# A hybrid decoder layer on 8 cores: gated tiles ahead of the q tiles, convolution products on VectorE

**Profile.** The page is one execution under the profiler, slowest core; times in us unless marked ns, Lnnn a source line. Parts: engine busy times, 40 slices in busy tenths (PEclk is TensorE's granted clock), DMA queues, the critical chain, the costliest instruction groups (busy, mean ns, idle before and its releaser), DMA issues.

```text
span 579.2 us, 9235 instructions; the slowest of 8 cores (576.3 to 579.2 us)
## 1 busy us (share of the span) xinstructions
PE 544.4 (94%) x2948; PEld 372.1 (64%) x2948; DVE 470.4 (81%) x567; ACT 381.8 (66%) x465; POOL 150.2 (26%) x117
## 2 busy tenths in 40 slices
PE   6899999996997899999999999999999999999971
PEld 5888899993555566666666666666666666655740
DVE  0044548899988788999999999999999999898886
ACT  0145540313894888888888888888888888777770
POOL 0300046684000314321222222122322212222111
PEclk8999999998899799999999999999999999999987
DMA  8999999998999999999999999999999999999981
GB/s 217 322 304 319 341 327 332 342 338 319 311 345 348 312 321 332 335 345 342 346 319 343 341 341 339 347 322 339 340 333 341 339 336 336 332 338 338 306 208 52
DMA packets 28859, 185.15 MB, mean 320 GB/s; under 512 B 3234, under 2 KB 4328, under 8 KB 7424
## 3 DMA queue, kind: packets, MB, share of 16 engines
q1 hardware_dynamic: 28092, 183.52, 95.4%
q10 hardware_dynamic: 720, 1.04, 0.5%
HBM read 182.94 MB, written 1.62 MB: 319 GB/s over the span
## 4 chain that ended last, share of the span: by engine, by line
PE 67%; SPq 10%; DMA 9%; DVE 5%; issue 4%; ACT 3%; POOL 1%; DVEq 1%; ACTq 0%; POOLq 0%
PE psum L429 17%; PE psum L430 16%; PE psum L433 16%; PE psum L417 12%; SPq L394 8%; DMA sb_ring<-w_down 6%; DMA sb_ring<-w 3%; DVE sb_work L839 2%; POOL sb_late L1019 1%; DVE sb_w_lo L348 1%; ACT sb_w_hi L342 1%; PE psum L467 1%; PE psum L485 1%; DVE sb_bank_stats L876 1%; PE psum L450 1%
## 5 line engine op out<-in xcount | busy, mean ns | idle before, releaser
L348 DVE TENSOR_TENSOR sb_w_lo<-sb_ring,sb_w_hi 128x2048 fp32r<-128x2048 f32 (+2 forms) x153 | 334.4, 2205 | 29.1 <-ACT sb_w_hi L342 26.9
L342 ACT ACTIVATE sb_w_hi<-sb_ring 128x2048 fp32r<-128x2048 f32 (+2 forms) x153 | 277.9, 1822 | 61.5 <-PE psum L433 45.1
L429 PE MATMUL psum<-sb_w_hi,sb_mix_hi 128*70 128x512 f32 (+1 forms) x412 | 162.3, 396 | 1.6 <-ACT sb_w_hi L342 1.3
L430 PE MATMUL psum<-sb_w_hi,sb_mix_lo 128*70 128x512 f32 (+1 forms) x412 | 161.1, 393 | 0.0
L433 PE MATMUL psum<-sb_w_lo,sb_mix_hi 128*70 128x512 f32 (+1 forms) x412 | 110.7, 391 | 3.3 <-DVE sb_w_lo L348 3.3
L1032 POOL COPY sb_work<-sb_work 128x8 f32<-128x8 f32 (+1 forms) x44 | 49.5, 1154 | 234.2 <-ACT sb_work L726 234.2
L417 PE MATMUL psum<-sb_ring 128*128 128x100 f32 (+2 forms) x832 | 101.9, 283 | 5.5 <-DMA sb_ring<-w 5.5
L417 PEld LDWEIGHTS psum<-sb_ring 128*128 128x128 f32 x832 | 98.6, 193 | 11.3 <-issue 11.2
L433 PEld LDWEIGHTS psum<-sb_w_lo,sb_mix_hi 128*70 128x70 f32 x412 | 57.3, 141 | 41.8 <-issue 6.9
L429 PEld LDWEIGHTS psum<-sb_w_hi,sb_mix_hi 128*70 128x70 f32 x412 | 58.1, 141 | 39.2 <-issue 4.1
L430 PEld LDWEIGHTS psum<-sb_w_hi,sb_mix_lo 128*70 128x70 f32 x412 | 58.1, 141 | 36.1 <-issue 1.1
(11 more groups left out here) (109 smaller groups left out, 313.6 us busy)
## 6 DMA issues: line engine op xcount, KB each, us to landing
sb_ring<-w_up SPq DMA_DIRECT2D x86, 1024.0 KB, 19.3
sb_ring<-w_down SPq DMA_DIRECT2D x39, 1024.0 KB, 21.6
sb_ring<-w SPq DMA_DIRECT2D x25, 1024.0 KB, 25.2
sb_ring<-w_out SPq DMA_DIRECT2D x16, 1024.0 KB, 10.5
sb_ring<-w_down SPq DMA_DIRECT2D x4, 512.0 KB, 29.3
sb_ring<-w_down SPq DMA_DIRECT2D x8, 256.0 KB, 21.3
sb_ring<-x SPq DMA_DIRECT2D x4, 396.0 KB, 6.7
sb_ring<-ln SPq DMA_DIRECT2D x2, 560.0 KB
```

The costliest lines, as they stand in the source:

```text
L342: act.activation(w_hi[:, n % SPLITS, cols], ring[:, slot(n), cols], ACT.Copy).then_inc(hi_made, 1)
L348: dve.tensor_tensor(w_lo[:, n % SPLITS, cols], ring[:, slot(n), cols], w_hi[:, n % SPLITS, cols].bitcast(F32), ALU.subtract).then_inc(lo_m ...
L429: pe.matmul(out, hi, w, start=start, stop=False, skip_group_check=True)
L430: pe.matmul(out, lo, w, start=False, stop=False, skip_group_check=True)
```

**Timings so far.**

| what | value |
|---|---|
| median of 3 runs | 580.05 us |
| profiled execution, its own time | 580.74 us |
| its span (slowest core, 5) | 579.2 us |
| spans of the 8 cores | 576.3 to 579.2 us |
| TensorE (PE) busy | 544.4 us, 94% |
| VectorE (DVE) busy | 470.4 us, 81% |
| ScalarE (ACT) busy | 381.8 us, 66% |
| GpSimd (POOL) busy | 150.2 us, 26% |
| moved by DMA | 185.15 MB, mean 320 GB/s |
| chain that ended last | PE 67%, SyncE's queue 10%, DMA 9%, DVE 5% |

**Task.**

```python
proj = x @ w_in + b_in                       # columns: q | k | v | a, g
attn = attend_with_sinks(q, k, v, mask, sinks)        # window 128, 16 heads, 2 kv heads
c = causal_dwconv(conv_hist, a * sigmoid(g), conv_w, conv_b)   # 31 taps, 1024 channels
c = silu(layer_norm(c, conv_ln_g, conv_ln_b))
x = layer_norm(ALPHA * x + concat(attn, c) @ w_out + b_out)
h = causal_dwconv(ffn_hist, x @ ffn_w_up, ffn_conv_w, ffn_conv_b)   # 3 taps
x = layer_norm(ALPHA * x + (silu(hg) * hu) @ ffn_w_down)
```

**Change tried.** The order of the w_in tiles becomes k, v, the eight g and a pairs, then the q tiles, and the attention's slots move with the q tiles and into the first w_out chunks. The convolution's products are computed on VectorE. The convolution's norm is spread over the q tiles, its swish comes at the first w_out chunk, and the w_out chunks are taken in the order 0 to 3, 8 to 15, 4 to 7. The mixer's slot is refilled five chunks later in the stream. PSUM banks are dealt out anew, and some small loads are issued at other places.

```diff
-ACC_BANKS = (0, 1, 6, 7)
+ACC_BANKS = (4, 5, 6, 7)
+EARLY_AGAIN = 5
+ORDER = (*range(EARLY_AGAIN), SLOTS - 1, *range(EARLY_AGAIN, SLOTS - 1))
-STREAM = [("out", k) for k in range(KT)]
+EARLY = 4
+STREAM = [("out", k) for k in (*range(EARLY), *range(N_PAIRS, KT), *range(EARLY, N_PAIRS))]
-        TURN, WEIGH, SCORES, STAT, ROWS = 2, 3, 4, 2, 4
+        TURN, WEIGH, SCORES, STAT, ROWS = 2, 3, 0, 3, 4
-        K_TILE, V_TILE, Q0, GLU0 = 0, 1, 2, 2 + N_PAIRS
+        K_TILE, V_TILE, GLU0, Q0 = 0, 1, 2, 2 + 2 * CT
...
+        def place(n):
+            return n if n < SLOTS - 1 else ORDER[(n - (SLOTS - 1)) % SLOTS]
         def slot(n):
-            i = n % SLOTS
+            i = place(n)
...
             def slot_free(n):
                 if n < RAW_SLOTS:
                     sp.wait_ge(chunk_done, N_RAW - RAW_SLOTS + n + 1)
-                elif n < SLOTS:
+                elif n < SLOTS - 1:
                     sp.wait_ge(chunk_done, N_RAW)
                     sp.wait_ge(x_scaled_ready, KT)
-                    if slot(n) == MIXER_SLOT:
-                        sp.wait_ge(attn_out, N_PAIRS)
-                        sp.wait_ge(products_ready, len(PIECES) * CT)
-                        sp.wait_ge(stored, 16 * 4)
+                elif earlier(n):
+                    sp.wait_ge(*lo_made(earlier(n)[-1]))
                 else:
-                    sp.wait_ge(*lo_made(n - SLOTS))
+                    sp.wait_ge(attn_out, N_PAIRS)
+                    sp.wait_ge(conv_done, CT)
+                    sp.wait_ge(stored, 16 * 4)
...
 TensorE
+            for i in range(2 * CT):
+                tile(GLU0 + i, for_glu, GLU_W)
...
             for j in range(N_PAIRS):
                 tile(Q0 + j, own, PAD_W)
+                if j == 1:
                     pe.wait_ge(channels_summed, 1)
                     pe.matmul(mean_of(PAD_W), mean_c[:, :], channel_sum[:, 0, :], start=True, stop=True).then_inc(mean_done, 1)
                 attention(j)
+                if j == 3:
                     pe.wait_ge(channels_summed, 2)
                     pe.matmul(var_of(PAD_W), mean_c[:, :], channel_sum[:, 1, :], start=True, stop=True).then_inc(var_done, 1)
-            for i in range(2 * CT):
-                tile(GLU0 + i, for_glu, GLU_W)
-                attention(N_PAIRS + i)
+            attention(N_PAIRS)
+            residual(x_scaled)
+            for n, (_, k) in enumerate(STREAM[:KT]):
...
+                by_rows(n, mix_hi[:, k, :], mix_lo[:, k, :], n == KT - 1)
+                attention(N_PAIRS + 1 + n)
...
 ScalarE
+            for i in range(CT):
+                gate(i)
...
+            for j in range(N_PAIRS):
+                if j == 2:
+                    conv_square()
+                q_out(j)
                 attention(j)
+                if j == 3:
+                    next_table(0, ACT.Sqrt)
+                    conv_deviation()
+                    next_table(1, ACT.Exp)
+                if j >= N_PAIRS - SPLITS:
+                    split_hi(act, j - (N_PAIRS - SPLITS))
+            attention(N_PAIRS)
...
+                if now == 0:
+                    conv_swish(0)
+                    conv_swish(1)
+                if now < N_PAIRS:
+                    attention(N_PAIRS + 1 + now)
...
 VectorE
+            def conv_products(i):
+                for n, (first, count, start) in enumerate(PIECES):
+                    if i:
+                        dve.wait_ge(conv_summed, len(PIECES) * (i - 1) + n + 1)
+                    rows = bass.AP(tensor=ring, offset=GLU_AT + i * G_COLS + start, ap=[[SLOTS * CHUNK, P], [1, count], [1, TAPS]])
+                    w = par[:, PARAM_AT["conv_w"] + i * TAPS:PARAM_AT["conv_w"] + (i + 1) * TAPS]
+                    dve.tensor_tensor(products[:, first:first + count, :], rows,
+                                      w.unsqueeze(1).broadcast_to([P, count, TAPS]), ALU.mult).then_inc(products_ready, 1)
...
             for i in range(CT):
                 glu_rows(i)
+                dve.wait_ge(glu_ready, i + 1)
+                conv_products(i)
+                conv_rows(i)
             sum_channels(0, conv[:, :, :])
+            for slot_of in range(1, N_PAIRS + 1):
+                if slot_of == 2:
+                    conv_centre()
+                if slot_of == 3:
+                    dve.wait_ge(squared, 1)
+                    sum_channels(1, square[:, :, :])
+                if slot_of == 4:
+                    conv_scale()
+                attention(slot_of)
+                if slot_of >= N_PAIRS - SPLITS + 1:
+                    low(slot_of - (N_PAIRS - SPLITS + 1))
...
 GpSimd
-            for i in range(CT):
-                pool.wait_ge(glu_ready, i + 1)
-                for n, (first, count, start) in enumerate(PIECES):
...
-                    pool.tensor_tensor(products[:, first:first + count, :], rows,
-                                       w.unsqueeze(1).broadcast_to([P, count, TAPS]), ALU.mult).then_inc(products_ready, 1)
```

More of the change, by code:

```diff
@@ L229, in mean_of @@
         def mean_of(w):
-            return psum[:, STAT, 0:w]
+            return psum[:, STAT, P:P + w]
         def var_of(w):
-            return psum[:, STAT, P:P + w]
+            return psum[:, STAT, 2 * P:2 * P + w]
         def pcol(name, i=0):
@@ L282, in evacuated @@
                 return v_ready, 1
-            if t < GLU0:
+            if t >= Q0:
                 return q_ready, t - Q0 + 1
@@ L289, in raw_slot, with earlier @@
             return c % RAW_SLOTS
+        def place(n):
+            return n if n < SLOTS - 1 else ORDER[(n - (SLOTS - 1)) % SLOTS]
         def slot(n):
-            i = n % SLOTS
+            i = place(n)
             return (N_RAW + i) % RAW_SLOTS if i < RAW_SLOTS else i
+        def earlier(n):
+            return [m for m in range(n) if place(m) == place(n)]
         def raw_loaded(c):
@@ L306, in loaded @@
             raw = len(range(s, N_RAW, RAW_SLOTS)) - (s == 0) if s < RAW_SLOTS else 0
-            return w_loaded[s], 16 * (raw + n // SLOTS + 1)
+            return w_loaded[s], 16 * (raw + len(earlier(n)) + 1)
         ln2 = [ring[0:OWN, slot(len(STREAM) + i), :] for i in range(2)]
@@ L365, in _ @@
                 if c == 2:
+                    sp.dma_start(conv_hist, dram["conv_hist"]).then_inc(conv_loaded, 16)
+                if c == 5:
                     sp.dma_start(mask[:, :], dram["mask"]).then_inc(att_loaded, 16)
@@ L368, in _ @@
                     sp.dma_start(v_tok[:, 2, :], dram["v_hist"]).then_inc(att_loaded, 16)
-                if c == 5:
-                    sp.dma_start(conv_hist, dram["conv_hist"]).then_inc(conv_loaded, 16)
                 if c == 16:
@@ L482, in weigh @@
                     pe.wait_ge(attn_out, j)
+                else:
+                    pe.wait_ge(std_ready, 1)
                 for kv in range(N_KV):
@@ L516, in attention @@
                     scores(slot - 1)
-            for j in range(N_PAIRS):
-                tile(Q0 + j, own, PAD_W)
-                if j == 0:
+            for i in range(2 * CT):
+                tile(GLU0 + i, for_glu, GLU_W)
+                if i == 1:
                     pe.wait_ge(par_loaded, 16)
-                    pe.wait_ge(att_loaded, 16 * 3)
                     pe.wait_ge(v_ready, 1)
@@ L526, in _ @@
                     pe.transpose(psum[0:OWN, TURN, P:2 * P], vT[:, WINDOW:XW], ident[:, :]).then_inc(v_turned, 1)
-                attention(j)
-            for i in range(2 * CT):
-                tile(GLU0 + i, for_glu, GLU_W)
-                attention(N_PAIRS + i)
[L533 to L538, removed]
+            for j in range(N_PAIRS):
+                tile(Q0 + j, own, PAD_W)
+                if j == 1:
                     pe.wait_ge(channels_summed, 1)
                     pe.matmul(mean_of(PAD_W), mean_c[:, :], channel_sum[:, 0, :], start=True, stop=True).then_inc(mean_done, 1)
-                if n == 5:
+                attention(j)
+                if j == 3:
                     pe.wait_ge(channels_summed, 2)
                     pe.matmul(var_of(PAD_W), mean_c[:, :], channel_sum[:, 1, :], start=True, stop=True).then_inc(var_done, 1)
-                if n < N_PAIRS:
-                    pe.wait_ge(attn_out, n + 1)
-                else:
-                    pe.wait_ge(mix_ready, (n - N_PAIRS) // 4 + 1)
-                by_rows(n, mix_hi[:, n, :], mix_lo[:, n, :], n == KT - 1)
+            pe.wait_ge(q_ready, N_PAIRS)
+            attention(N_PAIRS)
+            pe.wait_ge(x_scaled_ready, KT)
+            residual(x_scaled)
+            for n, (_, k) in enumerate(STREAM[:KT]):
+                if k < N_PAIRS:
+                    pe.wait_ge(attn_out, k + 1)
+                else:
+                    pe.wait_ge(mix_ready, (k - N_PAIRS) // 4 + 1)
+                by_rows(n, mix_hi[:, k, :], mix_lo[:, k, :], n == KT - 1)
+                attention(N_PAIRS + 1 + n)
             keep_clock(IDLE_NORM)
@@ L640, in conv_square @@
```

(47 more changed lines are left out.)

**Predicted.** The prediction took DMA to bound the end, with TensorE 94% busy; an earlier TensorE would regain about 3 us of idle DMA time, the rest of its lead becoming waits for weights, giving 577.0 us, range 573.5 to 581.0.

**After the run.** Change in run time: +1.7%.

| | before | after |
|---|---|---|
| median time | 580.33 us (4 runs, 579.95 to 580.69) | 590.77 us (4 runs, 590.24 to 591.49) |
| ratio | | 1.0166, 95% interval 1.0138 to 1.0194 |
| span profiled (slowest core) | 579.2 us | 588.8 us |
| DMA queues' shares of the span, summed | 96.3% | 95.0% |
| first w_out product starts | 128.33 us | 142.62 us |

The kernel is slower by 10.4 us. Several experiments ran on chips where the kernel before was often disturbed on one die or the other, so beside each time stands a second measure, "by the cores": the median span of all cores whose granted clock was above 0.955, less the same for the kernel before on the same chip. For the change itself that is 585.4 - 577.4 = +8.0 us, the first from 32 cores and the second from the 8 of one execution.

A forecast was written before the change was run, and what follows sets the result against it.

The forecast's parts named there:

- The end belongs to the DMA, and an early or late TensorE counts only by the DMA time it saves or wastes.: Whole kernel: the chain of waits goes back over w_down transfers; idle DMA to save is 2.6 us, by bytes 4.5 us.
- In the gated tiles TensorE sets the pace, the products fit on VectorE, and a stall behind GpSimd goes.: Gated tiles: VectorE needs 6.2 us a channel tile, products 2.4 us of it, against TensorE's 7.2 us for two weight tiles.
- The last weight tile ends near 130 us in place of 138.: End of the w_in tiles: with gated tiles before q tiles, the last one ends near 130 us in place of 138.
- 5 to 8 us earlier: After w_out: TensorE enters the first layer norm some 5 to 8 us earlier than before the change.
- The q tiles cost 40 to 46 us with the attention.: q tiles, now last of the w_in tiles: about 40 to 46 us together with the attention.
- The norm is finished by then, so w_out runs without its stalls, and DMA regains 3 us.: w_out chunks: no convolution norm stalls, slots keep coming free, and DMA regains most of its idle time, about 3 us.
- The strongest way to the other side: q tiles: VectorE lags, TensorE's tiles end near 145 us, DMA idles about 5 us more: 585 us; slower given 0.14.

**Why the prediction was wrong.**

The forecast was 577.0 us, and 590.77 us were measured. The main cause of the slowdown is the convolution's norm, which the change spreads over the q tiles, between the attention's steps: with the norm, its swish and the w_out order put back, and all the rest of the change kept, the kernel took 578.8 and 580.0 us against 580.3 us before. Those runs are of different chips; on one chip the median span of the cores with a granted clock above 0.955 was 575.7 us in that kernel and 575.45 us in the kernel before.

Point by point:

- **The end belongs to the DMA, and an early or late TensorE counts only by the DMA time it saves or wastes.** This held. The bytes are the same, and idle DMA time grew from 21.4 to 29.4 us while the span grew by 9.6 us. It also bounded the gain at a few microseconds from the start, while a TensorE that comes late wastes DMA time without such a bound: it reached the first layer norm 10.7 us late, and 8.0 us of DMA time were lost.
- **In the gated tiles TensorE sets the pace, the products fit on VectorE, and a stall behind GpSimd goes.** The first two held. The last 14 gated tiles took 50.2 us, 3.6 us each, with no wait. The three products of a channel tile took 2.56 us where 2.4 us were estimated. With the products back on GpSimd nothing was gained. But there was no stall of TensorE to remove: in the kernel before, eight gated tiles took 28.77 us, also 3.6 us each, and TensorE was busy for all 43.38 us from 84.92 to 128.3 us.
- **The last weight tile ends near 130 us in place of 138.** The first number came out by luck, the second was misread. With the norm taken out of the q tiles TensorE was through with them at 121.7 us; the norm's waits and the low clock, which the forecast had at nothing, brought it to 130. The last tile of the kernel after starts its last product at 130.3 us, but that of the kernel before did so at 126.5 us, not at 138. The tiles' line (shortest/median/longest ns, first to last start), before and after:

```profile
L417 PE MATMUL psum<-sb_ring x832: 244/275/668, 6.9 to 126.5; 128*128 128x100 f32 x103, 128*128 128x96 f32 x51, 128*128 128x198 f32 x13
```

```profile
L429 PE MATMUL psum<-sb_ring x832: 248/275/528, 7.0 to 130.3; 128*128 128x100 f32 x103, 128*128 128x96 f32 x51, 128*128 128x198 f32 x13
```

  What ends near 138 us in the kernel before is GpSimd's last product (138.5 us), with VectorE's last sums behind it until 140.6 us. TensorE was already in w_out then, from 128.3 us on. So there was no lead to be had from the start: the forecast of "5 to 8 us earlier" compared a new number with the wrong old one.
- **The q tiles cost 40 to 46 us with the attention.** Too short for this kernel. They began at 81.6 us and TensorE was through with them at 130.5 us, 49 us; with the norm taken out of them it was 38 us (83.9 to 121.7 us), so the norm is what the term left out. And w_out could start only at 142.6 us, since the attention of the last pair now has no tiles to hide behind: its scores, exponentials, turning and the residual come between. Before, this tail lay under the gated tiles, and w_out followed the last tile after 1.5 us. With the norm taken out of the q tiles the gap was about as long (121.7 to 133.6 us), so it belongs to the new order of the tiles and not to the norm.
- **The norm is finished by then, so w_out runs without its stalls, and DMA regains 3 us.** This is the step that failed: TensorE was to enter the first layer norm 5 to 8 us earlier and entered it 10.7 us later, and the norm's cost in the q tiles stood at nothing. The first layer norm starts so before, after, and with the norm back between the w_out chunks:

```profile
184.62 2.48 DVE L876 BATCH_NORM_STATS2 sb_bank_stats<-psum 70x6 f32<-70x512 f32 x4
```

```profile
195.34 2.48 DVE L900 BATCH_NORM_STATS2 sb_bank_stats<-psum 70x6 f32<-70x512 f32 x4
```

```profile
186.10 2.48 DVE L898 BATCH_NORM_STATS2 sb_bank_stats<-psum 70x6 f32<-70x512 f32 x4
```

  From w_out's first product (128.3, 142.6 and 133.6 us) that is 56.3 us before, 52.7 us after, and 52.5 us with the norm put back: moving the norm ahead bought w_out nothing, and the 3.8 us that w_out did gain came with the rest of the change. What the norm cost lies ahead of w_out, 142.6 against 133.6 us, 9.0 us. One attention step on VectorE and ScalarE takes 4.3 us at the least (VectorE takes up the maxima of two pairs at 97.73 and 102.02 us in the kernel with the norm put back, both times without having waited for TensorE), and a q tile with its share of attention takes TensorE 5.65 us.

```profile
97.73 0.83 DVE L821 SCALAR_TENSOR_TENSOR sb_work<-psum,sb_mask 70x652 f32<-70x652 f32 x1
...
102.02 0.83 DVE L821 SCALAR_TENSOR_TENSOR sb_work<-psum,sb_mask 70x652 f32<-70x652 f32 x1
```

  That leaves 1.35 us of room in a step. The norm put into one step a wait of 3.0 us for the deviation and 1.8 us of scaling on VectorE, and 3.1 us of root and table loads on ScalarE. In the kernel after, the starts of the maxima stand 5.6, then 10.0, then 8.3 us apart:

```profile
97.44 0.83 DVE L823 SCALAR_TENSOR_TENSOR sb_work<-psum,sb_mask 70x652 f32<-70x652 f32 x1
103.03 0.83 DVE L823 SCALAR_TENSOR_TENSOR sb_work<-psum,sb_mask 70x652 f32<-70x652 f32 x1
113.05 0.83 DVE L823 SCALAR_TENSOR_TENSOR sb_work<-psum,sb_mask 70x652 f32<-70x652 f32 x1 [0.90 <-PE psum L479]
121.33 0.83 DVE L823 SCALAR_TENSOR_TENSOR sb_work<-psum,sb_mask 70x652 f32<-70x652 f32 x1 [4.00 <-PE psum L479]
```

  The last of these gaps is no longer the norm but the clock: TensorE had stood idle for 3.4 and 1.4 us, and its granted clock was 0.65 at 112 to 121 us, so a tile took 6.36 us in place of 3.74. The prediction priced none of this; it had no row for the granted clock at the new idle time, and none for the table loads.
- **The strongest way to the other side** (VectorE lags in the q tiles, TensorE ends its tiles near 145 us, DMA idles 5 us more, 585 us) had the right direction and too small a chance and size. TensorE's tiles ended at 130.5 us, not at 145; it was w_out that began at 142.6 us. DMA idled 8 us more. It blamed VectorE's products, sums, attention and splits and did not name the norm: with the products back on GpSimd nothing was gained, nor with the low parts of the first three w_out chunks moved into VectorE's wait for the exponentials (589.0 us).

How the parts of the loss divide was followed by taking waits away one by one. The figure is the median span of the cores with a granted clock above 0.955, less that of the kernel before on the same chip, and 8.0 us for the change. A bank of its own for the norm's sums gave 6.75. When the variance's product also came one tile later, it was 10.8: the two short waits had become one of 5.6 us. Scaling one step later gave 6.9, with a wait of 3.2 us behind ScalarE's table loads. Only with the square root and its two loads left out was there no wait over 1 us in the q tiles, the clock stayed at 1.00 at 102 to 121 us, and the figure was 2.95. So in that kernel about 4 us hang on the root with its loads and the clock behind them, and about 3 us are left for the rest of the norm's work, the swish and the order, which were not separated. How much of the total is waiting and how much the lower clock wasn't settled: products put into the wait brought the next tile back to 3.8 us but ran 2.8 us past the wait's old end, and the kernel took 590.8 to 591.5 us.

**What to carry to other kernels.**

Before a side job is put beside a loop of several engines, measure the room in one step of the loop, here 5.65 - 4.3 = 1.35 us, and count the job's longest piece on each engine, table loads included; a job that is small in the sum can still be too long for one step. Taking away a semaphore wait moves the stall to the next engine's order as long as that piece stays in the loop. And read the old end of a stage from the engine that bounds the next one, not from the engine that finishes last.

**What the runs showed of the hardware.**

- What TensorE's idle time costs through the clock does not follow from its length alone. Behind an idle block of 5.6 us the next q tile took 6.3 us, in another kernel behind one of 3.2 us also 6.3 us, and behind one of 3.4 us 5.4 us; at full clock a tile takes 3.8 us. In the changed kernel, 1.4 us of idle time one tile behind the 3.4 us was followed by a tile of 6.4 us; with 0.4 us in its place the tile took 3.8 us. The granted clock was 0.50 from the end of the 5.6 us block to 121 us, the lower of the two levels of 1.2 and 2.4 GHz; values between are averages of both over a stretch.
- The 1.28 us of a table load carried no further gap behind it (0.02 us), so a switch to the root and back, with the root itself and a small instruction behind each load, took about 3.1 us (108.44 to 111.59 us, when ScalarE took up the next q tile).
- The products of 128x1023 elements took 1221 ns on VectorE, against a mean of 2351 ns on GpSimd before the change.
- While GpSimd worked on its products, some of VectorE's instructions took far longer than without it. In the kernel before, the low part of a w_out chunk that began at 133.76 us took 4.42 us, against 2.29 us for one at 142.53 us, behind GpSimd's end at 138.5 us; the 128x70 instruction behind each channel tile's sums took 945 ns in the mean, against 258 ns in the changed kernel. The sums of 128x1023 products took the same in both kernels (1208 and 1210 ns). What in GpSimd's work slows VectorE is not shown.
